# Values held still and turned weights streamed in the second layer's two attentions, with feature-major outputs

### Which function is being tuned?

```python
def chunked_rel_attention(q, k, v, rel_bias):            # band of up to 5 blocks of 128 keys
    ...
    probs = jax.nn.softmax(scores, axis=-1).astype(v.dtype)
    out = jnp.einsum("bhcqk,bckhd->bcqhd", probs, vb)
    return out.reshape(b, s, h * dh)

def stick_breaking_attention(q, k, v):                   # all earlier keys
    for blk in range(s // SB_BLOCK):
        ...
        weights = jnp.where(strict, jnp.exp(log_beta + log_tail), 0.0).astype(v.dtype)
        outs.append(jnp.einsum("bhqk,bkhd->bqhd", weights, v[:, :k_end]))
    return jnp.concatenate(outs, axis=1).reshape(b, s, h * dh)

def hybrid_layer(x, ...):
    ...
    mixed = jnp.concatenate([rms_norm(oa) * g_a, rms_norm(ob) * g_b], axis=-1) @ w_out
    x = x + gate_mix[:, None, :] * mixed
```

### Which lines change?

- In both attentions the 64 value columns of a block become the stationary operand and the 128 columns of the turned weights move past them. A block takes three matmuls of 128 columns where it took one of 128 and one of 64. The output stands feature-major on 64 partitions of PSUM, and ScalarE copies it to `rows2`, two heads under one another.
- Feature-major outputs can't be divided by the softmax sum in one column operation, so VectorE scales the probabilities of each step before they are turned (`scale2`), and `turn2` waits for that. `head_out` goes.
- `turn_mixed`, 16 jobs of four 128 x 128 transposes, goes; the output projection's operand is split from `rows2`.
- The squares are made and added by GpSimd (`add_squares`) and summed over the partitions by TensorE with a column of ones (`square_sums`); ScalarE's squares go.

```diff
+        sq_a = [place(f"sq_a{n}", [P, 2 * P], F32, R_A + (28 + n) * KB) for n in range(4)]
+        sq_b = [place(f"sq_b{n}", [P, 2 * P], F32, R_S + (5 * n + 4) * KB) for n in range(4)]
+        sq_pair = place("sq_pair", [P, 2 * P], F32, R_W + 4 * KB)
...
+        def out_features(side, pair, half):
+            return rows2[:, 2 * pair + half, side * HB:(side + 1) * HB]
...
+            def add_squares(side, totals, sem_, landed, pairs=range(4)):
+                for n in range(4 * pairs[0], 4 * pairs[-1] + 4):
+                    pair, half, part = n // 4, n % 4 // 2, n % 2
+                    f, total = out_features(side, pair, half)[:, part * 2 * P:(part + 1) * 2 * P], totals[n % 4]
+                    pool.wait_ge(landed, 4 * pair + 2 * half + 2)
+                    if n < 4:
+                        pool.tensor_tensor(total[:, :], f, f, ALU.mult).then_inc(sem_, 1)
+                    else:
+                        pool.wait_ge(sem_, max(2 * n - 4, 4))
+                        pool.tensor_tensor(sq_pair[:, :], f, f, ALU.mult).then_inc(sem_, 1)
+                        pool.wait_ge(sem_, 2 * n - 3)
+                        pool.tensor_tensor(total[:, :], total[:, :], sq_pair[:, :], ALU.add).then_inc(sem_, 1)
             for i in range(SEG["in2a"]["n"]):
                 for c in range(2 if i == 0 else 0, SEG["in2a"]["units"]):
                     split("in2a", i, c)
+                    if (i, c) in ((1, 2), (1, 5)):
+                        add_squares(0, sq_a, oa_sq, o_half, [c // 3])
             for c in range(5):
                 split("in2b", 0, c)
+                if c in (2, 4):
+                    add_squares(0, sq_a, oa_sq, o_half, [2 + c // 4])
+            pool.wait_ge(oa_sq, 28)
+            add_squares(1, sq_b, ob_sq, o_rows)
...
             def turn2(z):
-                pe.wait_ge(p_ready, N1 + z + 1)
+                pe.wait_ge(scaled, N1 + z + 1)
...
                 g = pair * 4 + qt // 4 * 2 + hh
                 if qt % 4 == 0 and g >= 2:
                     pe.wait_ge(o_half, g - 1)
                 pe.wait_ge(pt_lo_s, N1 + z + 1)
-                o = pt[:, hh, (qt % 4) * P:(qt % 4 + 1) * P]
+                o = pt[0:64, hh, (qt % 4) * P:(qt % 4 + 1) * P]
                 for j in range(n):
                     kt = qt - n + 1 + j
-                    pe.matmul(o.rearrange("p (a b) -> p a b", b=64), pT2_hi[:, z % 2, j * P:(j + 1) * P],
-                              v[:, kt, :, hh, :], start=j == 0, stop=False, skip_group_check=True)
-                    last = pe.matmul(o[:, 0:64], pT2_lo[:, z % 2, j * P:(j + 1) * P], v[:, kt, 0, hh, :],
-                                     start=False, stop=j == n - 1, skip_group_check=True)
+                    v_hi, v_lo = v[:, kt, 0, hh, :], v[:, kt, 1, hh, :]
+                    p_hi, p_lo = pT2_hi[:, z % 2, j * P:(j + 1) * P], pT2_lo[:, z % 2, j * P:(j + 1) * P]
+                    pe.matmul(o, v_hi, p_hi, start=j == 0, stop=False, skip_group_check=True)
+                    pe.matmul(o, v_hi, p_lo, start=False, stop=False, skip_group_check=True)
+                    last = pe.matmul(o, v_lo, p_hi, start=False, stop=j == n - 1, skip_group_check=True)
                 last.then_inc(pv_done, 1)
...
+            def square_sums(totals, ready, out_ap, done):
+                pe.wait_ge(*ready)
+                for r in range(out_ap.shape[1]):
+                    last = pe.matmul(out_ap[:, r:r + 1], totals[r // 2][:, r % 2 * P:(r % 2 + 1) * P],
+                                     ones[:, 0:1], start=True, stop=True)
+                last.then_inc(done, 1)
...
+                if z == NB + 1:
+                    square_sums(sq_a, (oa_sq, 28), pt[:, 3, HB - 8:HB], oa_sums)
...
                 if qt % 4 == c == 0 and half_of(z) >= 2:
                     pe.wait_ge(o_rows, half_of(z) - 1)
                 pe.wait_ge(b_ws, z + 1)
-                o = pt[:, hh, (qt % 4) * P:(qt % 4 + 1) * P]
+                o = pt[0:64, hh, (qt % 4) * P:(qt % 4 + 1) * P]
                 for j in range(nt):
-                    pe.matmul(o.rearrange("p (a b) -> p a b", b=64), wt_hi[:, z % 2, j * P:(j + 1) * P],
-                              v[:, kt0 + j, :, hh, :], start=j == c == 0, stop=False, skip_group_check=True)
-                    last = pe.matmul(o[:, 0:64], wt_lo[:, z % 2, j * P:(j + 1) * P], v[:, kt0 + j, 0, hh, :],
-                                     start=False, stop=j == nt - 1 and (c == 1 or qt < 4), skip_group_check=True)
+                    v_hi, v_lo = v[:, kt0 + j, 0, hh, :], v[:, kt0 + j, 1, hh, :]
+                    w_hi, w_lo = wt_hi[:, z % 2, j * P:(j + 1) * P], wt_lo[:, z % 2, j * P:(j + 1) * P]
+                    pe.matmul(o, v_hi, w_hi, start=j == c == 0, stop=False, skip_group_check=True)
+                    pe.matmul(o, v_hi, w_lo, start=False, stop=False, skip_group_check=True)
+                    last = pe.matmul(o, v_lo, w_hi, start=False, stop=j == nt - 1 and c == qt // 4,
+                                     skip_group_check=True)
                 last.then_inc(b_pv, 1)
-            def turn_mixed(b, bank):
-                if b < 8:
-                    half, src = b // 4, rows2[:, :, b % 4 * P:(b % 4 + 1) * P]
-                else:
-                    half, src = b // 4 - 2, rows2[:, :, HB + b % 4 * P:HB + (b % 4 + 1) * P]
-                for r in range(4):
-                    last = pe.transpose(bank[:, r * P:(r + 1) * P], src[:, 4 * half + r, :], ident[:, :])
-                last.then_inc(tp_done, 1)
...
-                if 74 <= s < 78:
-                    for b in range(2 * (s - 74), 2 * (s - 73)):
-                        if b < 2:
-                            pe.wait_ge(jb_lo, 4 * NJ1 + NL2 * 8)
-                        else:
-                            pe.wait_ge(tp_lo, TPJ["o2"] + b - 1)
-                        turn_mixed(b, pd[:, 0, b % 2 * HB:(b % 2 + 1) * HB])
-                elif 78 <= s < 94:
+                if 78 <= s < 94:
                     first_half_row(s - 78)
-                elif 94 <= s < 98:
-                    b = s - 86
-                    if b == 8:
-                        pe.wait_ge(o_rows, 14)
-                        pe.wait_ge(c0_free, 16)
-                    elif b >= 10:
-                        pe.wait_ge(tp_lo, TPJ["o2"] + b - 1)
-                    turn_mixed(b, pd[:, 0, b % 2 * HB:(b % 2 + 1) * HB])
+                elif s == 97:
+                    pe.wait_ge(c0_free, 16)
+                    square_sums(sq_b[0:2], (ob_sq, 24), pd[:, 0, 0:4], ob_sums)
...
             pe.wait_ge(o_rows, 16)
-            for b in range(12, 16):
-                if b >= 14:
-                    pe.wait_ge(tp_lo, TPJ["o2"] + b - 1)
-                turn_mixed(b, pt[:, 2 + b % 2, :])
+            square_sums(sq_b[2:4], (ob_sq, 28), pt[:, 0, 0:4], ob_sums)
+            pe.sem_inc(tp_done, 16)
...
+            def evac2(g):
+                pair, half, hh = g // 4, g // 2 % 2, g % 2
+                act.wait_ge(pv_done, N1 + 16 * pair + 8 * half + 6 + hh + 1)
+                act.activation(out_features(0, pair, half)[64 * hh:64 * hh + 64, :], pt[0:64, hh, :], ACT.Copy)\
+                    .then_inc(o_half, 1)
+            for z in range(N2 + 3):
+                g = half2_ended(z - 3)
+                if g is not None:
+                    evac2(g)
...
-            def mixed_hi(b, bank):
+            def mixed_hi(b):
                 job, half, kt = TPJ["o2"] + b, b // 4 % 2, b // 8 * 4 + b % 4
-                act.wait_ge(tp_done, job + 1)
+                bank = out_features(b // 8, b % 4, half)
+                if b == 8:
+                    act.wait_ge(c0_done, 16)
+                act.wait_ge(o_rows if b >= 8 else o_half, 4 * (b % 4) + 2 * half + 2)
                 act.activation(actT_hi[:, kt, half * HB:(half + 1) * HB], bank, ACT.Copy).then_inc(tp_hi, 1)
...
-            def ob_square(r, junk):
-                if r:
-                    act.wait_ge(ob_sq, r)
-                act.activation(junk, rows2[:, r, HB:D], ACT.Square, accum_out=ssq[:, 8 + r:9 + r]).then_inc(ob_sq, 1)
...
-                    act.activation(out_rows, o[:, :, 0:64], ACT.Copy).then_inc(o_cp, 1)
+                    act.activation(out_features(1, g // 4, g // 2 % 2)[64 * (g % 2):64 * (g % 2) + 64, :],
+                                   pt[0:64, g % 2, :], ACT.Copy).then_inc(o_rows, 1)
...
-            def head_out(g):
-                pair, half, hh = g // 4, g // 2 % 2, g % 2
-                dve.wait_ge(pv_done, N1 + 16 * pair + 8 * half + 6 + hh + 1)
-                c = slice(8 * hh + 4 * half, 8 * hh + 4 * half + 4)
-                head = 2 * pair + hh
-                o_out = rows2[:, 4 * half:4 * half + 4, 64 * head:64 * head + 64]
-                link(dve.reciprocal(rinv[:, c], den[:, c]))
-                o = pt[:, hh, :].rearrange("p (b n) -> p b n", n=P)
-                link(dve.tensor_copy(o_out, o[:, :, 0:64]))
-                link(dve.tensor_tensor(o_out, o_out, o[:, :, 64:P], ALU.add))
```

(87 more changed lines are left out.)

### Where does the old version spend its time?

The page is one execution under the profiler, slowest core; times in us unless marked ns, Lnnn a source line. Parts: engine busy times, 40 slices in busy tenths (PEclk is TensorE's granted clock), DMA queues, the critical chain, the costliest instruction groups (busy, mean ns, idle before and its releaser), DMA issues.

```text
span 2634.6 us, 32495 instructions
## 1 busy us (share of the span) xinstructions
PE 2556.0 (97%) x12496; PEld 2120.1 (80%) x12496; DVE 1533.7 (58%) x2345; ACT 793.5 (30%) x1353; POOL 189.3 (7%) x94
## 2 busy tenths in 40 slices
PE   8999999999999999998999999999999999999998
PEld 6777887888888888787888888887788888888886
DVE  6668365444444446656355588888566464646466
ACT  2245041110111011446334465554532121212122
POOL 6303400000000000000222200000000000000000
PEclk9986999999999999998999999998999999999999
DMA  4401603322332234013111001021012121212011
GB/s 123 36 9 64 94 28 96 94 84 80 96 94 83 74 98 127 17 54 111 33 35 35 27 23 33 17 97 41 17 56 65 32 64 32 64 32 66 29 56 72
DMA packets 201576, 157.05 MB, mean 60 GB/s; under 512 B 56184, under 2 KB 176512, under 8 KB 201472
## 3 DMA queue, kind: packets, MB, share of 16 engines
q1 hardware_dynamic: 183344, 124.94, 16.6%
q10 hardware_dynamic: 18128, 30.71, 4.4%
HBM read 147.23 MB, written 11.56 MB: 60 GB/s over the span
## 4 chain that ended last, share of the span: by engine, by line
PE 91%; DVE 5%; ACT 2%; issue 1%; DMA 1%; SPq 0%; ACTq 0%; DVEq 0%
PE pd L818 26%; PE pd L820 26%; PE pd L819 26%; PE pt L1338 1%; PE pd L1385 1%; PE pt L1416 1%; PE pd L1307 1%; PE pt L1400 1%; PE pt L818 1%; PE pt L1355 1%; PE pt L1418 1%; PE pt L838 1%; PE pt L820 1%; PE pt L819 1%; PE pt L1357 1%
## 5 line engine op out<-in xcount | busy, mean ns | idle before, releaser
L818 PE MATMUL pd<-actT_hi,st_hi 128*128 128x512 f32 x1872 | 749.9, 401 | 7.1 <-DVE st_lo L2233 3.7
L820 PE MATMUL pd<-actT_hi,st_lo 128*128 128x512 f32 x1872 | 734.2, 392 | 0.0
L819 PE MATMUL pd<-actT_lo,st_hi 128*128 128x512 f32 x1872 | 733.7, 392 | 0.0
L818 PEld LDWEIGHTS pd<-actT_hi,st_hi 128*128 128x128 f32 x1872 | 354.6, 189 | 78.1 <-ACT evac L1573 4.0
L820 PEld LDWEIGHTS pd<-actT_hi,st_lo 128*128 128x128 f32 x1872 | 354.1, 189 | 76.1
L819 PEld LDWEIGHTS pd<-actT_lo,st_hi 128*128 128x128 f32 x1872 | 354.7, 189 | 66.9
L818 PE MATMUL pd<-mv_hi,hid_hi 128*128 128x512 f32 x864 | 337.8, 391 | 3.5 <-DVE acc L2548 1.5
L819 PE MATMUL pd<-mv_lo,hid_hi 128*128 128x512 f32 x864 | 336.9, 390 | 0.0
L820 PE MATMUL pd<-mv_hi,hid_lo 128*128 128x512 f32 x864 | 336.7, 390 | 0.0
L1704 ACT ACTIVATE mv_hi<-raw 128x1024 fp32r<-128x1024 f32 x54 | 55.9, 1056 | 602.0 <-PE pd L820 478.1
L1573 ACT ACTIVATE evac<-pd 128x1024 f32<-128x1024 f32 x76 | 77.9, 1025 | 452.6 <-PE pd L820 452.6
(11 more groups left out here) (340 smaller groups left out, 3761.4 us busy)
## 6 DMA issues: line engine op xcount, KB each, us to landing
raw<-in_w_ff SPq DMA_DIRECT2D x64, 512.0 KB, 3.9
ada_raw<-in_w_ada ACTq DMA_DIRECT2D x64, 384.0 KB, 3.2
raw<-in_w_up SPq DMA_DIRECT2D x44, 512.0 KB, 3.8
raw<-in_w_in SPq DMA_DIRECT2D x30, 512.0 KB, 3.7
raw<-in_w_down SPq DMA_DIRECT2D x22, 512.0 KB, 3.3
acc<-in_x SPq DMA_DIRECT2D x16, 512.0 KB, 8.6
raw<-in_w_out SPq DMA_DIRECT2D x12, 512.0 KB, 3.4
raw<-in_w_ple_gate SPq DMA_DIRECT2D x8, 512.0 KB, 3.8
```

Source lines behind the costliest of these rows:

```text
L818: pe.matmul(out_ap, a_hi, b_hi, start=start, stop=False, skip_group_check=check)
L819: pe.matmul(out_ap, a_hi, b_lo, start=False, stop=False, skip_group_check=check)
L820: return pe.matmul(out_ap, a_lo, b_hi, start=False, stop=stop, skip_group_check=check)
```

### How fast was the old version?

| | |
|---|---|
| median of 3 runs | 2643.29 us (2640.94 to 2649.07) |
| profiled execution, span | 2634.6 us |
| PE busy | 2556.0 us, 97% |
| PEld (weight loads) busy | 2120.1 us, 80% |
| DVE, ACT, POOL busy | 1533.7, 793.5, 189.3 us |
| chain that ended last | PE 91%, DVE 5%, ACT 2% |

### What happened to the run time?

New time over old: 1.0062, so slower.

The changed kernel takes 2658.47 us, the median of 20 runs (2640.72 to 2665.39), against 2639.16 us for the kernel before, measured beside it (20 runs); the ratio is 1.0062, 95% interval 1.0048 to 1.0077. It is slower, by about 16 us by this ratio (the two medians lie 19 us apart). The profiled execution has a span of 2659.3 us.

A forecast was written before the change was run, and what follows sets the result against it. Taking TensorE as the bound where the change acts, the prediction summed 9 (stick-breaking) + 4 (chunked) + 7 (transposes) + 2 (idle time) = 22 us off 2643, so 2621 us, with 2600 to 2650 us 8 times in 10.

The forecast's parts named there:

- the chunked attention: 240 chunked blocks: shorter matmuls hold 9.6 us, of which 4 us was counted because scaling the weights lengthens the chain.
- the matmuls' gain: Weights-times-values blocks, both attentions: 0.22 us falls to 0.18 us, saving 0.04 us in each of 528 blocks, 21 us.
- the scaling: Chunked attention: scaling the weights adds about 0.6 us of VectorE to each step, in the chain ahead of the turn.
- The rival of the forecast: All 528 blocks: 64-column loads cost the same, each matmul stays 0.11 us, about 2692 us; slower given 0.15.
- The forecast's price for moving 128 columns: Matmuls on TensorE: moving 128 columns takes 0.05 to 0.06 us where no load stands before it.
- The stick-breaking attention: 288 stick-breaking blocks: shorter matmuls hold 11.5 us, of which 9 us was counted since VectorE is close behind.
- the squares: Squares moved to GpSimd: claimed to lie off the path, with no term in the sum.
- The turns: Transposes of outputs removed: 7 us for the transposes plus 2 us of TensorE's idle time around the first turns.
- 64 transposes: Transposes of outputs (48 in one group), each loading 128 columns: about 0.11 us each, 7 us in all, saved.
- idle time: Around the first turns TensorE stands idle 4.2 us at a clock of 0.87; 2 us of it counted as gain.

### Why was the prediction wrong?

**The main cause.** The kernel became 16 us slower because the copy of finished outputs (PSUM to SBUF) was put first in each round of ScalarE's queue in the chunked attention. It waits for products of step z-3 that TensorE issues behind the next projections, up to 5.11 us, and behind it stands the copy of the turned weights of step z-2, on which the next turn depends. With that one copy moved to the end of its round the stage from the first low part of the turned weights to the last fell from 274.2 to 247.0 us, 27.2 us, and the kernel from a ratio of 1.0062 to 0.9967 of the kernel before (interval 0.9939 to 0.9996). So the change without this order is a gain of about 9 us, of which the interval leaves 1 to 16, and the order alone turned it into a loss.

Busy us of that stage (length, then PE, PEld, DVE, ACT, POOL, granted clock) in the kernel before, the changed one, and with the copy moved, then one short stretch of the changed one:

```profile
1269.28:1519.97 250.69, 243.48 (x1580) 212.62 (x1581) 124.78 (x392) 100.88 (x219) 58.18 (x24) 1.00 0.11 31
1276.74:1550.93 274.19, 242.81 (x1816) 205.93 (x1816) 155.99 (x461) 107.22 (x234) 74.27 (x48) 0.99 0.10 29
1271.00:1518.00 247.00, 237.59 (x1816) 203.27 (x1816) 153.04 (x460) 108.39 (x233) 74.99 (x48) 1.00 0.11 32
1455.00:1458.00 3.00, 3.00 (x9) 2.32 (x8) 1.29 (x4) 0.13 (x1) 0.00 (x0) 0.50 0.00 0
```

TensorE stood idle for 7.2, 31.4 and 9.4 us. So 22.0 of the 27.2 us are waits, and in the other 5.2 TensorE was busy longer with the same 1816 matmuls. In part that is the clock: with the waits there are two stretches at a granted clock of 0.50 (1315 to 1318 us and the one shown), and the two other kernels have none in this stage.

**The step that failed: the chunked attention.** It was forecast as 4 us faster, the matmuls' gain of 9.6 less 5.6 for the scaling, and came out 23.5 us slower. The forecast named a longer chain, but put it on the scaling alone. The scaling is free: without it the stage took 273.8 instead of 274.2 us, and with the copy moved as well 246.9 instead of 247.0. What the forecast left out was the order in ScalarE's queue: it put ScalarE's new copies of outputs at nothing. ScalarE was busy only about 39% of the stage (107 of 274 us), but it runs its queue in order here, and the wait of one instruction is passed on to those behind it: a turn that was over before 1442 us was copied at 1445.56, behind a copy of outputs that had waited 5.11 us. With the copy moved the stage is 3.7 us faster than before (247.0 against 250.7), close to the 4 that were forecast, but that is luck: of the two terms neither came out: the scaling costs next to nothing, and the stage shows 5.9 us less busy time of TensorE (243.5 to 237.6), less 2.2 us of waits.

**The rival of the forecast didn't come.** The slower outcome was to come from a load that costs as much for 64 stationary columns as for 128. The loads of the changed kernel (timeline of PEld):

```profile
1440.45 0.14 PEld L1380 LDWEIGHTS pt<-pT_hi,v2a 128*64 128x64 f32 x1
1440.51 0.13 PEld L1378 LDWEIGHTS pt<-pT_hi,v2a 128*64 128x64 f32 x1
```

and of the kernel before, two loads of 128 columns and one between the scores:

```profile
1440.12 0.19 PEld L1355 LDWEIGHTS pt<-v2a,pT_hi 128*128 128x128 f32 x1
1440.23 0.19 PEld L1357 LDWEIGHTS pt<-v2a,pT_lo 128*128 128x128 f32 x1
...
1446.12 0.18 PEld L1307 LDWEIGHTS pd<-k_lo2a,q_hi2a 64*128 64x128 f32 x1
```

The new ones follow one another by 0.06 us, where 128-column loads took 0.11. The Trainium skill, "TensorE: Matmul & The Clock Gate", section "LDWEIGHTS (loading the stationary operand)", gives a load's time as its columns over 1.2, in ns; by that 64 columns are an estimate of 53 ns, and the 0.06 us of the trace fit it. The matmuls of 128 moving columns start 0.06 us apart as well, so the trace gives a bound for the load and doesn't show which of the two sets the pace.

The forecast's price for moving 128 columns, 0.05 to 0.06 us, was right in size but read from the wrong place: it took it from score matmuls of the kernel before (1446.12, 1446.17 and 1446.23 us) before which it saw no load, and the last line above is a load among them.

**The matmuls' gain was right in kind and too large.** 0.04 us was counted for every one of 528 blocks, 21 us, and a block did fall from 0.22 to 0.18 us. But the gain comes only from the second block of a step on. A step with four transposes and one block, to the second matmul behind it, first in the kernel before (timeline of PE):

```profile
1786.98 0.60 PE L1400 MATMUL pt<-ident,stick 128*128 128x128 f32 x4
1787.33 0.30 PE L1416 MATMUL pt<-v2b,wt_hi 128*128 128x128 f32 x1
...
1787.87 0.40 PE L819 MATMUL pd<-w_lo,actT_hi 128*128 128x512 f32 x1
```

and in the changed kernel:

```profile
1661.55 0.60 PE L1432 MATMUL pt<-ident,stick 128*128 128x128 f32 x4
1661.90 0.30 PE L1450 MATMUL pt<-wt_hi,v2b 128*64 128x128 f32 x1
...
1662.44 0.40 PE L843 MATMUL pd<-actT_lo,st_hi 128*128 128x512 f32 x1
```

Both take 0.89 us from the first line to the last: between transposes and projections the first block saves nothing. In the chunked attention, behind projections, it even takes 0.18 us where it took 0.14 (1444.19 to 1444.33 us before). There are 160 steps, 64 in the chunked attention and 96 in the other, where a query tile with more than four blocks is two steps. With one block less in each there are 368 blocks at 0.04 us, at most 15 us instead of 21.

**The stick-breaking attention: 9 us forecast, 2.3 measured in its first three pairs of heads.** These hold 72 steps with 216 blocks, so by the count above 144 blocks or 5.8 us. TensorE stands idle there for under 0.5 us in either kernel, so its own starts show where the gain went, here by the first transpose of a step:

| us between TensorE's turns | before | changed | difference |
|---|---|---|---|
| 1st step to 25th | 68.95 | 67.17 | -1.78 |
| 25th to 28th | 7.66 | 9.61 | +1.95 |
| 28th to 72nd | 127.10 | 124.51 | -2.59 |

In three steps about 2 us went back. The squares, once summed by ScalarE, are now added over the partitions by TensorE, and the inverse roots from them, 14 small instructions on VectorE, stand ahead of the low part that TensorE waits for. The forecast put the squares off the path. TensorE in the kernel before, TensorE in the changed one, VectorE and again TensorE in the changed one:

```profile
1599.24 0.39 PE L820 MATMUL pd<-actT_hi,st_lo 128*128 128x512 f32 x1
1599.47 0.27 PE L1400 MATMUL pt<-ident,stick 128*128 128x128 f32 x1
```
```profile
1628.09 0.39 PE L844 MATMUL pd<-actT_hi,st_lo 128*128 128x512 f32 x1
1628.32 1.84 PE L1398 MATMUL pt<-ones,sq_a 128*128 128x1 f32 x16
1630.02 0.31 PE L1432 MATMUL pt<-ident,stick 128*128 128x128 f32 x1
```
```profile
1632.02 0.17 DVE L2452 TENSOR_SCALAR rsq_v<-pt 128x8 f32<-128x8 f32 x1 [2.67 <-ACT wt_hi L1903]
...
1635.23 0.29 DVE L2446 TENSOR_TENSOR wt_lo<-pt,wt_hi 128x128 fp32r<-128x128 f32 x1
```
```profile
1635.67 0.41 PE L1432 MATMUL pt<-ident,stick 128*128 128x128 f32 x2 [0.24 <-DVE wt_lo L2446]
```

The 16 matmuls of the sums hold the next turn back from 1628.32 to 1630.02, 1.70 us; the inverse roots, from 1632.02 to 1635.23, left TensorE idle for 0.24 us. The other steps gained 4.4 us where the count gives 5.8 for all. A part of that is steps with scores behind the products: four blocks there took 0.99 us before (1599.49 to 1600.48) and take 0.90 (1630.09 to 1630.99), 0.09 us less where the count gives 0.12. No run moved the sums or the inverse roots, so this account rests on the traces alone.

**The turns: 9 us forecast (7 for 64 transposes, 2 for idle time), 3.7 measured.** Behind the last scan the kernel is 5.5 us faster: the last 16 transposes, with a wait between them, held 1852.47 to 1855.49 us there. But the last pair, where most of the transposes were, is 1.8 us slower. VectorE is busy nearly all the time in the steps around them (5.93 of 6 us in the stretch below), so taking work off TensorE gave only idle time, and TensorE came to the output projection at the lower of its two clocks. The sums of squares also took back a part: behind the last turns they are 16 more matmuls in two groups, which hold the next matmul back by 1.67 and 0.81 us. The first matmuls of the output projection, behind the turns, in the kernel before:

```profile
1753.48 0.47 PE L818 MATMUL pd<-w_hi,actT_hi 128*128 128x512 f32 x1 [1.79 <-DVE actT_lo L2479]
1753.79 0.40 PE L819 MATMUL pd<-w_lo,actT_hi 128*128 128x512 f32 x1
1754.02 0.39 PE L820 MATMUL pd<-w_hi,actT_lo 128*128 128x512 f32 x1
```

and in the changed kernel, with the stretch of their start (busy us by engine, granted clock after the engines):

```profile
1782.30 0.77 PE L842 MATMUL pd<-w_hi,actT_hi 128*128 128x512 f32 x1 [2.74 <-DVE actT_lo L2465]
1782.86 0.63 PE L843 MATMUL pd<-w_lo,actT_hi 128*128 128x512 f32 x1
1783.29 0.63 PE L844 MATMUL pd<-w_hi,actT_lo 128*128 128x512 f32 x1
```
```profile
1778.00:1784.00 6.00, 3.22 (x13) 2.80 (x14) 5.93 (x10) 3.23 (x7) 0.00 (x0) 0.50 0.64 257
```

TensorE was busy 3.22 us of these 6, its granted clock is 0.50 (1.2 GHz), where the kernel before had 1.00 from 1749 to 1760 us, and matmuls of 512 columns follow one another by 0.43 us where they took 0.23. The last of the 12 matmuls of this product starts 4.32 us after the first (1782.30 to 1786.62), where it was 2.59 (1753.48 to 1756.07): 1.7 us, about the 1.8 us of the pair.

**Summed up.** Forecast -22 us: -4, -9, -9. Traced +17.5 us: +23.5, -2.3, -3.7. With the copy moved -9.7 us: -3.7, -3.0, -3.0. The forecast's gain would have been high by a factor of two even without the misplaced copy.

### What carries over to other kernels?

When a change moves a copy to another engine, ask not only how busy that engine is, but what stands behind the copy in its queue and when the copy's own wait ends: in a queue that runs in order, as ScalarE's did here, later instructions wait too. Put an instruction whose result is needed late, and whose input comes late, behind those of the same round that the bounding engine waits for. A gain per instruction counts only where the stage was bound by that instruction; where another engine sets the pace, less work leaves idle time, and here also a lower clock.

### What did the runs show of the hardware that was not expected?

VectorE's scaling of 640 columns takes 0.55 us alone, but up to 2.01 us when GpSimd is at work. The timelines of DVE and POOL in the changed kernel:

```profile
1447.66 2.00 DVE L2411 TENSOR_SCALAR prob<-prob,rinv 128x640 f32<-128x640 f32 x1
...
1453.69 0.55 DVE L2411 TENSOR_SCALAR prob<-prob,rinv 128x640 f32<-128x640 f32 x1
```
```profile
1446.93 2.38 POOL L765 TENSOR_TENSOR st_lo<-raw,st_hi 128x1024 fp32r<-128x1024 f32 x1
```

The long one began 0.73 us into GpSimd's pass (1446.93 to 1449.31) and ended 0.35 us behind its end; 12 of the 64 scalings are at least 0.6 us longer than the shortest of their width, about 12 us in all, and each of the 12 overlaps a pass of GpSimd. The Trainium skill, "SBUF — State Buffer", section "Who interferes with whom", says that VectorE's `tensor_scalar` in a two-port mode and a GpSimd instruction exclude one another for a whole instruction; the trace fits that, but no run here shows the mode. It cost no time here, since without the scaling the stage took 273.8 us and with it 274.2.
